# Retention as a chunked recurrence, with the gate projection inside the forward pass

## What was changed

The all-pairs form is replaced by chunks of 256 tokens with a running state of 256x512 per head and direction. A backward pass projects V chunk by chunk, transposes K, and steps the backward state, of which a copy is kept for each chunk. A forward pass then handles one chunk at a time: its own 256x256 scores with a small decay table, the query times both states, the forward state step, the gate projection of the next chunk, normalisation, gating, transposition and store. V and G are projected with 512 columns in one multiplication instead of 256. The reciprocal root of the variance is taken by two GpSimd instructions (add, then power -0.5) in place of ScalarE's Sqrt and VectorE's reciprocal. The decay tables of all heads are made once, from a constant of 1028 columns. The weights of the next head's K and Q are loaded during the forward pass, the others during the earlier parts of the head. The diff, cut to its core (K and Q keep their code but for the weights and the banks):

```diff
-    xx = np.arange(STRIP, dtype=np.float32)[None, :]
-    dlt = (xx - XOFF - j).astype(np.float32)
...
-                        c0 = (2048 if kind == "v" else 4096) + h * 512 + half * 256
-                        wv, wb = load_w(wst_ring, wbf_ring, w_in_v, c0, 256, cast_eng="scalar")
-                        for t in range(18):
-                            if kind == "g" and t < 2:
-                                continue
-                            psp, pspb = psp_ring.next()
-                            def mmp(e, wv=wv, t=t, psp=psp):
-                                ins = None
-                                for kc in range(8):
-                                    ins = e.matmul(psp[:, 0:256], lhsT=hT[:, kc, t * 128:(t + 1) * 128], rhs=wv[:, kc, :],
-                                                   start=(kc == 0), stop=(kc == 7))
-                                return ins
-                            P.op("tensor", mmp, reads=[wb], writes=[pspb])
...
-                ktiles = [(0, -256), (1, -128)] + [(2 + t, 128 * t) for t in range(16)] + [(0, 2048), (1, 2176)]
-                LA = 2
...
-                    def s2():
-                        for qt in range(4):
-                            P.op("scalar", lambda e, qt=qt: e.activation(out=rstd[:, qt:qt + 1], in_=mv[:, qt, 1:2], func=AF.Sqrt, bias=EPS, scale=1.0),
-                                 reads=[sbbs[qt]], writes=[sbbs[qt]])
...
-                            def mms(e, pss=pss, kt=kt, qb=qb):
-                                ins = None
-                                for dc in range(2):
-                                    ins = e.matmul(pss[:], lhsT=KT[:, dc, kt * 128:(kt + 1) * 128], rhs=QT[:, dc, qb * 512:(qb + 1) * 512],
-                                                   start=(dc == 0), stop=(dc == 1))
-                                return ins
-                            P.op("tensor", mms, reads=[ktb[kt], qtb[qb]], writes=[pssb])
-                            x0 = qs - kp + XOFF
-                            Mv, Mb = M_ring.next()
-                            P.op("vector", lambda e, pss=pss, Mv=Mv, x0=x0: e.tensor_tensor(out=Mv[:], in0=pss[:], in1=Th[:, x0:x0 + 512], op=ALU.mult),
-                                 reads=[pssb, thb], writes=[Mb])
-                            Ms[stp] = (Mv, Mb)
...
-                            def mmy(e, Mv=Mv, kt=kt, ki=ki, nk=nk):
-                                ins = None
-                                for qt in range(4):
-                                    ins = e.matmul(psy[qt][:], lhsT=Mv[:, qt * 128:(qt + 1) * 128], rhs=Vt[:, kt, :],
-                                                   start=(ki == 0), stop=(ki == nk - 1))
-                                return ins
-                            P.op("tensor", mmy, reads=[Mb, vtb[kt]], writes=psyb)
...
+    ii = np.arange(256, dtype=np.float32)[None, :]
+    retc = np.concatenate([ii - j, ii - 128 - j, np.repeat(ii + 1, 128, 0), np.repeat(256 - ii, 128, 0),
+                           255 - j, 127 - j, j, 128 + j], axis=1).astype(np.float32)
...
+            def load(col0, ncols, dst, dstbuf):
+                sv, svb = wst_ring.next()
+                P.dma("sync", lambda e: e.dma_start(out=sv[:, :, 0:ncols], in_=w_in_v[:, :, col0:col0 + ncols]), writes=[svb])
+                P.op("scalar", lambda e: e.activation(out=dst, in_=sv[:, :, 0:ncols], func=AF.Copy), reads=[svb], writes=[dstbuf])
+            def load_kq(h):
+                load(1024 + h * 256, 256, wK[:], wKb)
+                load(h * 256, 256, wQ[:], wQb)
...
+                lb = lg[:, 4 + h:5 + h]
+                lf = lg[:, h:h + 1]
+                P.op("scalar", lambda e, h=h, lb=lb: e.activation(out=Th[:, h, :], in_=retc[:, 0:512], func=AF.Identity, scale=lb), reads=[rcb], writes=[tabb])
+                P.op("vector", lambda e, h=h: e.scalar_tensor_tensor(out=Th[:, h, :], in0=retc[:, 0:512], scalar=nlg[:, h:h + 1], in1=Th[:, h, :],
+                                                                    op0=ALU.mult, op1=ALU.max), reads=[rcb, tabb], writes=[tabb])
+                P.op("scalar", lambda e, h=h: e.activation(out=Th[:, h, :], in_=Th[:, h, :], func=AF.Exp, scale=-1.0), reads=[tabb], writes=[tabb])
+                for d, sc in ((0, lf), (1, lb)):
+                    P.op("scalar", lambda e, h=h, d=d, sc=sc: e.activation(out=rowfb[:, h, d, :], in_=retc[:, 512 + d * 256:512 + (d + 1) * 256], func=AF.Exp, scale=sc),
+                         reads=[rcb], writes=[tabb])
+                    P.op("scalar", lambda e, h=h, d=d, sc=sc: e.activation(out=wcol[:, h, d * 2:d * 2 + 2], in_=rex4[:, d * 2:d * 2 + 2], func=AF.Exp, scale=sc),
+                         reads=[rcb], writes=[tabb])
+            P.op("scalar", lambda e: e.activation(out=gC[:], in_=lg[:], func=AF.Exp, scale=256.0), writes=[tabb])
...
+            def proj512(ring, wt, wbufs, t):
+                psp, pspb = ring.next()
+                def mmp(e):
+                    ins = None
+                    for kc in range(8):
+                        ins = e.matmul(psp[:], lhsT=hT[:, kc, t * 128:(t + 1) * 128], rhs=wt[:, kc, :], start=(kc == 0), stop=(kc == 7))
+                    return ins
+                P.op("tensor", mmp, reads=wbufs, writes=[pspb])
+                return psp, pspb
+            def state_step(d, first, lhs, lhsb, c, copy_to, copyb, h):
+                ts = tiles(c)
+                def mmu(e):
+                    ins = None
+                    for dk in range(2):
+                        for jt in range(2):
+                            ins = e.matmul(psU[:, dk * 512:(dk + 1) * 512], lhsT=lhs[:, jt, dk * 128:(dk + 1) * 128], rhs=Vt[:, ts[jt], :],
+                                           start=(jt == 0), stop=(jt == 1))
+                    return ins
+                P.op("tensor", mmu, reads=[lhsb, vtb[ts[0]], vtb[ts[1]]], writes=psUb)
+                g = gC[:, d * 4 + h:d * 4 + h + 1]
+                if first:
+                    P.op("vector", lambda e: e.tensor_copy(out=S32[d][:], in_=psU), reads=psUb, writes=[s32b[d]])
+                else:
+                    P.op("vector", lambda e: e.scalar_tensor_tensor(out=S32[d][:], in0=S32[d][:], scalar=g, in1=psU, op0=ALU.mult, op1=ALU.add),
+                         reads=psUb + [s32b[d], tabb], writes=[s32b[d]])
+                P.op("scalar", lambda e: e.activation(out=copy_to, in_=S32[d][:], func=AF.Copy), reads=[s32b[d]], writes=[copyb])
...
+                            n_kq += 1
+                            if n_kq in (6, 12):
+                                load_half(2048 + h * 512, wV, wVb, n_kq // 6 - 1)
+                order = [-1] + list(range(7, -1, -1))
+                def vproj(c):
+                    for t in tiles(c):
+                        psp, pspb = proj512(v_ring, wV, wVb, t)
+                        P.op("scalar", lambda e, psp=psp, t=t: e.activation(out=Vt[:, t, :], in_=psp[:], func=AF.Copy), reads=[pspb], writes=[vtb[t]])
+                def ktm(c):
+                    ts = tiles(c)
+                    def tr4(e):
+                        ins = None
+                        for jt in range(2):
+                            for dc in range(2):
+                                o = jt * 256 + dc * 128
+                                ins = e.transpose(pst[:, o:o + 128], KT[:, dc, ts[jt] * 128:(ts[jt] + 1) * 128], identb[:])
+                        return ins
+                    P.op("tensor", tr4, reads=[kbuf(c)], writes=[pbR[7]])
+                    kb, kbb = Kb_ring.next()
+                    if c != 0:
+                        for jt in range(2):
+                            P.op("vector", lambda e, jt=jt: e.tensor_scalar(out=kb[:, jt, :], in0=pst[:, jt * 256:(jt + 1) * 256],
+                                                                           scalar1=wcol[:, h, 2 + jt:3 + jt], scalar2=None, op0=ALU.mult),
+                                 reads=[pbR[7], tabb], writes=[kbb])
+                    if c != 7:
+                        for jt in range(2):
+                            P.op("scalar", lambda e, jt=jt: e.activation(out=Kf[:, c + 1, jt, :], in_=pst[:, jt * 256:(jt + 1) * 256], func=AF.Copy,
+                                                                        scale=wcol[:, h, jt:jt + 1]), reads=[pbR[7], tabb], writes=[kfb[c + 1]])
+                    return kb, kbb
+                vproj(-1)
+                hnd = ktm(-1)
+                kq_stage2(*kq_pending)
+                Sf_next = Sf_ring.next()
+                for i, c in enumerate(order):
+                    if i + 1 < len(order):
+                        nx = order[i + 1]
+                        vproj(nx)
+                        nhnd = ktm(nx)
+                    if i == 2 or i == 4:
+                        load_half(4096 + h * 512, wGt, wGtb, i // 2 - 1)
+                    if c != 0:
+                        dest = 7 if c < 0 else c - 1
```

(144 more changed lines are left out.)

233 lines of the change are left out of this document (59 added, 174 removed).

## What the kernel has to compute

```python
def chunk_scan(q, k, v, log_a, s0, include_diag):
    '''Chunkwise linear recurrence h_t = exp(a_t) h_{t-1} + k_t v_t^T, y_t = q_t h_t.'''
    ...
    return y.reshape(b, L, g, r, p), s_final

def bidir_scan(q_c, k_c, v_c, a_c, q_l, k_l, v_l, a_l):
    ...
    yc_f, sc_f = chunk_scan(q_c, k_c, v_c[0], a_c[0], s0, True)
    yl_f, _ = chunk_scan(q_l, k_l, v_l[0], a_l[0], sc_f, True)
    yc_b, sc_b = chunk_scan(flip(q_c), flip(k_c), flip(v_c[1]), flip(a_c[1]), s0, False)
    yl_b, _ = chunk_scan(flip(q_l), flip(k_l), flip(v_l[1]), flip(a_l[1]), sc_b, False)
    return yc_f + flip(yc_b), yl_f + flip(yl_b)

    # in merge_branches, retention part
    yr = y_ret.reshape(b, L, RET_HEADS, RET_DV)
    mu = jnp.mean(yr, axis=-1, keepdims=True)
    var = jnp.mean(jnp.square(yr - mu), axis=-1, keepdims=True)
    yr = ((yr - mu) * lax.rsqrt(var + EPS)).reshape(b, L, RET_V) * p['ret_gn_w']
    o_ret = (yr * jax.nn.silu(g_ret)) @ p['w_ret_o']
```

## Where the time went without the edit

| | us |
|---|---|
| median of 3 runs | 4035.08 |
| range of the runs | 4027.17 to 4113.29 |
| span of the profiled execution (slowest core) | 4027.9 |
| TensorE (PE) busy in the span | 2515.2 |
| VectorE (DVE) busy | 1737.8 |
| ScalarE (ACT) busy | 1341.8 |
| GpSimd (POOL) busy | 515.8 |

### Profiler output for the unedited kernel

The page is one execution under the profiler, slowest core; times in us unless marked ns, Lnnn a source line. Parts: engine busy times, 40 slices in busy tenths (PEclk is TensorE's granted clock), DMA queues, the critical chain, the costliest instruction groups (busy, mean ns, idle before and its releaser), DMA issues.

```text
span 4027.9 us, 49014 instructions; the slowest of 8 cores (4001.4 to 4027.9 us)
## 1 busy us (share of the span) xinstructions
PE 2515.2 (62%) x15552; PEld 1579.3 (39%) x15552; DVE 1737.8 (43%) x2966; ACT 1341.8 (33%) x3063; POOL 515.8 (13%) x526
## 2 busy tenths in 40 slices
PE   7358679688688536556366363663646635394974
PEld 7335354263263325334153251532524424142431
DVE  0432524415425365564654646656466465010111
ACT  0233242341331325344263352543525435111121
POOL 0020120111201011010110111101101011303213
PEclk9579899899899757767577686776867767697997
DMA  4320110210200100101001000010000000414113
GB/s 134 105 76 17 52 56 6 65 38 11 80 11 17 54 6 6 37 1 33 10 1 42 1 26 17 1 43 1 22 21 1 27 1 28 150 63 146 63 56 133
DMA packets 143692, 166.85 MB, mean 41 GB/s; under 512 B 5072, under 2 KB 128464, under 8 KB 143312
## 3 DMA queue, kind: packets, MB, share of 16 engines
q1 hardware_dynamic: 138960, 146.94, 11.9%
q0 software_dynamic: 4480, 16.78, 1.1%
HBM read 138.54 MB, written 25.17 MB: 41 GB/s over the span
## 4 chain that ended last, share of the span: by engine, by line
PE 43%; DVE 24%; ACT 12%; issue 10%; DMA 5%; POOL 3%; DVEq 1%; ACTq 0%; SPq 0%; POOLq 0%
DVE s_acc L776 8%; PE ps_all L617 7%; PE ps_all L505 6%; PE ps_all L1047 6%; ACT s_Dec L913 5%; PE ps_all L899 4%; PE ps_all L741 3%; PE ps_all L600 3%; DVE s_S L858 3%; PE ps_all L1054 3%; PE ps_all L439 2%; PE ps_all L288 2%; PE ps_all L760 2%; DMA s_xF<-x 2%; PE ps_all L797 1%
## 5 line engine op out<-in xcount | busy, mean ns | idle before, releaser
L606 DVE TENSOR_TENSOR s_M<-ps_all,s_Th 128x512 bf16<-128x512 f32 x320 | 216.0, 689 | 438.9 <-PE ps_all L600 438.8
L913 ACT ACTIVATE s_Dec<-ps_all,s_nacum 128x128 f32<-128x128 f32 x1024 | 372.8, 366 | 96.0 <-PE ps_all L903 10.3
L856 PE MATMUL ps_all<-s_raw,s_B_tm 128*128 128x256 bf16 x272 | 98.5, 374 | 411.4 <-POOL s_raw L841 275.8
L617 PE MATMUL ps_all<-s_Vt,s_M 128*128 128x512 bf16 x1280 | 336.5, 391 | 27.4 <-DVE s_M L606 15.3
L899 PEld LDWEIGHTS ps_all<-s_ssdc,s_a 128*128 128x128 f32 x2048 | 339.7, 234 | 16.7
L776 DVE SCALAR_TENSOR_TENSOR s_acc<-s_raw,s_vecs,s_acc 128x2308 f32<-128x2308 f32 x128 | 335.6, 2622 | 14.0 <-DVE s_acc L776 0.9
L899 PE MATMUL ps_all<-s_ssdc,s_a 128*128 128x128 f32 x2048 | 337.3, 319 | 0.0
L1047 PE MATMUL ps_all<-s_yblk,s_wA 128*128 128x512 bf16 x1024 | 235.2, 383 | 133.3 <-DMA s_yblk<-yrT_scr 79.0
L760 PE MATMUL ps_all<-s_hT,s_wbfS 128*128 128x512 bf16 (+1 forms) x1216 | 277.3, 393 | 27.3 <-ACT s_wbfS L225 27.3
L505 PE MATMUL ps_all<-s_wbfR,s_hT 128*128 128x256 bf16 x2176 | 248.1, 277 | 44.8 <-ACT s_wbfR L225 29.5
L505 PEld LDWEIGHTS ps_all<-s_wbfR,s_hT 128*128 128x128 bf16 x2176 | 214.7, 99 | 78.3 <-issue 51.0
(11 more groups left out here) (155 smaller groups left out, 4267.4 us busy)
## 6 DMA issues: line engine op xcount, KB each, us to landing
s_wstR<-w_in SPq DMA_DIRECT2D x24, 1024.0 KB, 5.5
s_wstS<-w_in SPq DMA_DIRECT2D x32, 512.0 KB, 3.9
s_wst<-w_mod SPq DMA_DIRECT2D x12, 1024.0 KB, 5.2
s_dl<-dlt SPq DMA_DIRECT2D x32, 280.0 KB, 3.0
s_xt<-x SPq DMA_DIRECT2D x16, 512.0 KB, 3.7
yrT_scr<-s_yT POOLq DMA_DIRECT2D x16, 512.0 KB, 3.4
s_wstS<-w_in SPq DMA_DIRECT2D x8, 1024.0 KB, 5.2
ysT_scr<-s_ysT POOLq DMA_DIRECT2D x8, 1024.0 KB, 6.7
```

The costliest lines, as they stand in the source:

```text
L606: P.op("vector", lambda e, pss=pss, Mv=Mv, x0=x0: e.tensor_tensor(out=Mv[:], in0=pss[:], in1=Th[:, x0:x0 + 512], op=ALU.mult), reads=[pssb ...
L617: ins = e.matmul(psy[qt][:], lhsT=Mv[:, qt * 128:(qt + 1) * 128], rhs=Vt[:, kt, :], start=(ki == 0), stop=(ki == nk - 1))
L856: P.op("tensor", lambda e, d=d, t=t, bi=bi: e.matmul(bank(bi)[:, 0:256], lhsT=B_tm[:, t, :], rhs=xw_all[:, d, t, :], start=True, stop=True ...
L913: P.op("scalar", lambda e, Dec=Dec, d=d, r=r, q=q, t=t, sbk=sbk: e.activation(out=Dec[:, d, r, :], in_=bank(sbk[d])[:, r * 128:(r + 1) * 1 ...
```

## Expected

TensorE was taken to bound the retention stage; 319 us less TensorE work, plus 60 us of waits given back, less 35 us for forward-pass waits, made 344 us, giving 3690 us, between 3600 and 3810.

## On the chip

New time over old: 0.8918, so faster.

The kernel after takes 3596.52 us as the median of 4 runs (3588.47 to 3600.4), against 4033.43 us before: a ratio of 0.8918 with a 95% interval of 0.8899 to 0.8936, or 437 us less. I had forecast 3690 us with 3600 to 3810 as the range, so the direction was right and the gain was larger than I had said. In some executions the cores of one die have a lower granted clock and the time is some per cent longer; the ratios and the times of the experiments go by the other executions, which are one of four with the multiplications put back, two of four with the strip and the casts moved, and three or more elsewhere.

What follows compares the result with a forecast made beforehand.

Steps and rivals of the forecast that it cites:

- TensorE bounds the stage: Retention stage: TensorE busy 861 of 1080 us and the bound, VectorE at 413 us and the others lower.
- The price of a multiplication: All-pairs scores and V multiplications in retention: 0.276 us each, 529 us in all; their replacements 194 us at that step.
- TensorE's whole time: Retention: TensorE's part shrinks by 529 - 210 = 319 us.
- the projections left at their cost: Projections in retention: columns unchanged, 0.114 us per 256, so no change in cost.
- 16 us added for transposing K: Retention: 144 transposes of K priced like multiplications of 256 columns, 16 us.
- The waits: TensorE's 219 us idle in retention: about 60 us back from casts and normalisation, about 35 us taken by the forward pass.
- weight casts and the normalisation that trails a head: Retention: these give back over a quarter of TensorE's 219 us idle time, about 60 us.
- The hand-overs of the forward pass: Statistics, power, scaling and gating pass through three engines; their waits take back about 35 us.
- the gate projection covers this chain: Forward pass: the next chunk's gate projection, 3.6 us, covers most of the chain from statistics to gating.
- The way to the other side: Power on GpSimd or hand-overs hold each of 32 chunks some 14 us longer, TensorE loses clock: 4140 us; slower, chance 0.02.

## Afterwards

### Why the prediction was right in direction and too small in size

**The main cause.** The change took 1216 multiplications of 512 columns off the engine that bounds the stage. Putting just these back into the kernel after cost 250 us of the 437 us gained. The other 187 us came from waits and other work of TensorE that vanished with the rewriting: 144 us were reached by rearranging the all-pairs kernel without any recurrence (0.9643 of the kernel before, 0.9621 to 0.9665), and 43 us are left that no run isolates. By the stage views, 1080 us before and 898 us with the multiplications put back, 140 us of the 187 are idle time of TensorE and 42 us are its other work.

**TensorE bounds the stage: right.** It was busy 861 of 1080 us before and 559 of 647 us after, and the multiplications put back, 260 us of its time, made the stage 251 us longer.

**The price of a multiplication: too high.** I had added the busy times of the score and output rows and divided by their number, 0.276 us each, which made 336 us for the 1216. With the 1216 put back each was worth 0.214 us of TensorE's time, and all of them 250 us of the kernel's. The two rows alternate on a pipelined engine, and their busy times overlap: the seven rows of multiplications in the stage before add up to 968 us, where the stage view, which counts overlapping instructions once, has 861. The right figure could be read before, from the dense pieces of the chain of waits:

```profile
904.20 0.86 PE ps_all L617 x4
...
905.49 0.86 PE ps_all L617 x4
```

From the one to the next four multiplications with V and two of the scores take 1.29 us, 0.215 us each.

**TensorE's whole time: near by luck.** I had forecast that it falls by 319 us, and the stage view shows 302 us. Two errors cancelled. The multiplications were priced 76 us too high (336 against 260 us), and all its other work, the projections left at their cost and 16 us added for transposing K, fell by these 42 us instead of growing by 16: TensorE was busy 861 us before and 819 us with the multiplications put back. The wider projections and a granted clock of 0.97 instead of 0.92 go with that; no run parts the two.

**The waits: the step that failed.** I had given back 60 us, over a quarter of TensorE's idle time by estimate, for weight casts and the normalisation that trails a head, and taken 35 us for new hand-overs, 25 us net. Measured, TensorE's idle time in retention fell by 131 us, from 219 to 88.5 us. I never asked what released these waits. The largest single part was missing from my sum: the remaking of the decay strip held ScalarE at each boundary between heads, so that TensorE stood for 26.4 us; with the strip moved among the projections the kernel before took 48 us less. At the boundary I had named only the normalisation, which is its last and smallest part, 7.7 us of wait once the strip is moved. Casting the weights ahead of their use took 35 us more off. Wider projections, two tiles for each transposition copy and less waiting for the gate's evacuation took about another 61 us (from 0.9794 to 0.9643 of the kernel before).

**The hand-overs of the forward pass: too dear.** I had taken 35 us for them. Output multiplications wait 9.4 us in all for the scaling. That the gate projection covers this chain was right: with it done ahead of the pass the kernel took 75 us more, and this wait grew by 60 us; TensorE's busy time grew as well, by 25 us, at a granted clock of 0.92 instead of 0.96.

**The way to the other side: it did not come.** I had named as a rival that the power on GpSimd or the hand-overs hold each chunk some 14 us longer and TensorE loses its clock. The power takes 0.72 us for the two tiles of a chunk. Replaced by Sqrt on ScalarE and reciprocal on VectorE it made the kernel 12 us slower, with intervals that overlap, so this part of the change carries hardly any of the gain. The granted clock rose from 0.92 to 0.96 instead of falling.

Against the time of the kernel the two errors of size had opposite signs, 86 us too much for the multiplications (336 against 250 us) and some 180 us too little for the rest, and left the forecast 93 us short.

### What to carry to other kernels

Before a stage is rewritten, list what released the idle time of its bounding engine and follow each long wait back past the engine that is named last: here the profile named GpSimd's gating, and most of the wait was a table remade on ScalarE and VectorE, which had ended 7.5 us before TensorE resumed. Price a multiplication from a dense stretch or from the stage view, not by dividing the busy time of rows that alternate. When one rewriting changes both the amount of work and its order, put the work back alone and change the order alone: only then is it known which of the two paid.

### What the runs showed of the hardware

- The granted clock of TensorE was higher where it stood idle for less of the stage: 0.92 in retention before (idle 219 of 1080 us), 0.96 after (idle 88.5 of 647 us), 0.97 with the multiplications put back (79 of 898 us), and again 0.92 with the gate projection outside (152 of 735 us). In that last run the same work cost 25 us more of busy time.
- A switch of ScalarE's function table took 1283 ns, with 63 such loads recorded in retention when Sqrt was taken in each chunk, 81 us of ScalarE's time. The kernel took some 12 us more, with intervals that overlap, since most of their time filled waits of ScalarE, which fell from 144 to 80 us at these places.
- A power of -0.5 on 128x2 values took GpSimd 717 ns, against 219 ns for an addition on the same tile.
- The duration of one 128x512 multiplication, 379 ns, is not its price: in a dense stretch they started 0.216 us apart, and two rows that alternated showed 0.379 us of busy time for each instruction.
